# Another order for the opening and the first pass of a hybrid decoder layer: output weights, x tiles, block 2's in-projection and the pool map

### Which function is being tuned?

```python
def _layer(x, ...):
    h = _rmsnorm(x, norm_mix_g)
    proj = h @ w_in
    u, v = proj[..., :D_S5], proj[..., D_S5:]
    y_s5, new_re, new_im = _s5_mixer(u, ...)       # diagonal complex scan, Re(C h) + D u, GELU, GLU
    y_pool, new_pool = _pool_mixer(v, ...)         # trailing means (2, 4, 8, 16) minus the token, a map per group
    x = x + jnp.concatenate([y_s5, y_pool], axis=-1) @ w_out
    h = _rmsnorm(x, norm_ffn_g)
    y_ffn, new_conv = _conv_ffn(h, conv_buf, ffn_w_up, ffn_conv_w, ffn_conv_b, ffn_w_down)
    x = x + y_ffn
    return x, new_re, new_im, new_pool, new_conv
y_prompt = _rmsnorm(xp, norm_final_g)
```

### Which lines change?

Eight things move; the arithmetic stays. SyncE issues block 1's store to `um` ahead of the loads of x tiles 12 to 15. ScalarE copies block 1's u half ahead of its part of the cast to `T8m`, and runs one element of GELU early. The first half of `w_out` is loaded after block 0's `u8` has landed and ahead of four row-norm steps; the second half now also waits for block 0's `yg`. GpSimd's second halo copy and the sample's row norm stand ahead of that wait. The pool map of block 0 is split: two groups ahead of the sums from the states, two behind, and their evacuations likewise. The last two transposed tiles of block 2 come after block 1's chunk states. Block 2's in-projection makes m 4 to 7 first, then m 0 to 3.

```diff
@@ -291,9 +291,11 @@
         place[name] = len(ring)
         ring.extend([(freed_by, count)] * n)
 
+    nth_in = lambda b, m: (m + 4) % 8 if b == 2 else m
+
     def turns_in(b, ms):
         for m in ms:
-            turn(("i", b, m), s_iev, 8 * b + m + 1)
+            turn(("i", b, m), s_iev, 8 * b + nth_in(b, m) + 1)
 
     def turns_tr1(b, ts):
         for t in ts:
@@ -315,16 +317,17 @@
     turn(("k",), s_kd, 1, 2)
     turns_tr1(1, range(4))
     turns_in(1, range(8))
-    turns_tr1(2, range(4))
+    turns_tr1(2, (0, 1))
     turns_four("pm", 0, s_pev)
+    turns_tr1(2, (2, 3))
     for b in range(1, NBLK):
         if b < last:
-            turns_in(b + 1, range(4))
+            turns_in(b + 1, range(4, 8) if b == 1 else range(4))
         turns_four("gl", b - 1, s_mix)
         if b == last:
             turns_tr2(b - 2)
         if b < last:
-            turns_in(b + 1, range(4, 8))
+            turns_in(b + 1, range(4) if b == 1 else range(4, 8))
         if b == 2:
             turn(("gl", "s"), s_sth, 1, 2)
         if b == 1:
@@ -399,7 +402,7 @@
 
 
         def u_out(b):
-            e.wait_ge(s_iev, 8 * b + 4)
+            e.wait_ge(s_iev, 8 * b + (8 if b == 2 else 4))
             dst = um_d[b].rearrange("(j h) (x f) -> j x h f", j=T8, x=8)
             for j in range(T8):
                 e.dma_start(out=dst[j], in_=uJ[:, j, :, :].rearrange("p k c -> p (k c)")).then_inc(s_um, 16)
@@ -452,9 +455,9 @@
         e.wait_ge(s_kdo, 16)
         for j in range(T8):
             e.dma_start(out=T8s[:, j, :, :].rearrange("p g h -> p (g h)"), in_=kd_d[16 * (7 - j):16 * (7 - j) + 128, :]).then_inc(s_t8, 16)
+        u_out(1)
         for n in range(12, 16):
             x1_load(n)
-        u_out(1)
         u_in(1)
         y_out(0)
         y_in(0)
@@ -638,10 +641,10 @@
                             ins = e.matmul(y8(a, q), lhsT=C8[r, ri, q, :, :], rhs=Hb[r, ri, q, 0:CH], start=False, stop=(q % 8 == 7 and ri == 1), tile_position=(64 * a, 0))
                 ins.then_inc(s_y2)
 
-        def pool_map(b):
+        def pool_map(b, gs=range(4)):
             e.wait_ge(s_poolw, 16)
             e.wait_ge(s_pld, 4 * b + 4)
-            for g in range(4):
+            for g in gs:
                 take(("pm", b, g))
                 e.matmul(rb(("pm", b, g)), lhsT=pool_w[:, g, :], rhs=pooled[:, g, :], start=True, stop=True).then_inc(s_pm)
 
@@ -715,22 +718,24 @@
         within_chunks(0)
         norm1_tr(2, 0)
         norm1_tr(2, 1)
+        pool_map(0, (0, 1))
         from_states(0)
-        norm1_tr(2, 2)
-        norm1_tr(2, 3)
-        pool_map(0)
+        pool_map(0, (2, 3))
 
         for b in range(1, NBLK):
 
             chunk_states(b)
+            if b == 1:
+                norm1_tr(2, 2)
+                norm1_tr(2, 3)
             if b < last:
-                in_proj(b + 1, range(4))
+                in_proj(b + 1, range(4, 8) if b == 1 else range(4))
             gate_proj(b - 1)
             within_chunks(b)
             if b == last:
                 norm2_tr(b - 2)
             if b < last:
-                in_proj(b + 1, range(4, 8))
+                in_proj(b + 1, range(4) if b == 1 else range(4, 8))
             if b == 2:
                 e.wait_ge(s_syg, 1)
                 take(("gl", "s"), 2)
@@ -907,7 +912,7 @@
 
         def evac_in(b, ms):
             for m in ms:
-                e.wait_ge(s_i, 8 * b + m + 1)
+                e.wait_ge(s_i, 8 * b + nth_in(b, m) + 1)
                 if b > 0 and m == 0:
 
                     e.wait_ge(s_um, 128 * b)
@@ -921,11 +926,11 @@
                 else:
                     e.activation(out=v_sb[:, m - 4, 16:16 + BT], in_=src, func=AF.Copy).then_inc(s_iev)
 
-        def evac_pool(b):
+        def evac_pool(b, gs=range(4)):
             e.wait_ge(s_ps2, 1)
             if b >= 1:
                 e.wait_ge(s_op, 4 * b)
-            for g in range(4):
+            for g in gs:
                 e.wait_ge(s_pm, 4 * b + g + 1)
                 if b == 0 and g == 0:
                     e.wait_ge(s_kd, 1)
@@ -1053,13 +1058,14 @@
         normed1(6)
         evac_tr1(1, 1)
         normed1(7)
+        e.activation(out=thS[:, 0, 0:1], in_=stat[:, 63:64], func=AF.Gelu)
         evac_tr1(1, 2)
         evac_tr1(1, 3)
         for n in range(8, 12):
             square1(n)
+        evac_in(1, range(4))
         e.wait_ge(s_t8, 16 * T8)
         e.activation(out=T8m[:, 0::2], in_=T8s[:, :, 0::2, :].rearrange("p j g h -> p g j h"), func=AF.Copy).then_inc(s_t8a)
-        evac_in(1, range(4))
         normed1(8)
         normed1(9)
         evac_in(1, range(4, 8))
@@ -1068,18 +1074,22 @@
         evac_tr1(2, 1)
         normed1(11)
         gelu_y(0)
+        evac_pool(0, (0, 1))
         evac_tr1(2, 2)
         evac_tr1(2, 3)
-        evac_pool(0)
+        evac_pool(0, (2, 3))
         square1(SAMP1)
-        normed1(SAMP1)
 
         n3 = t1(3, 0)
         for b in range(1, NBLK):
-            if b + 2 <= last:
+            if b == 1:
+                evac_in(2, (4,))
+                normed1(SAMP1)
                 square1(n3)
+                evac_in(2, (5,))
                 square1(n3 + 1)
-            if b < last:
+                evac_in(2, (6, 7))
+            elif b < last:
                 evac_in(b + 1, range(4))
             if b == 2:
 
@@ -1096,7 +1106,7 @@
                 square1(n3 + 3)
                 normed1(n3)
             if b < last:
-                evac_in(b + 1, range(4, 8))
+                evac_in(b + 1, range(4) if b == 1 else range(4, 8))
             if b == 2:
                 e.wait_ge(s_sgl, 1)
                 e.activation(out=thS[:], in_=rb(("gl", "s"))[:, 0:4 * NS].rearrange("p (k n) -> p k n", k=4), func=AF.Tanh, scale=0.5).then_inc(s_sth)
@@ -1630,20 +1640,23 @@
         def inv2(b, t):
             inv_rms(17 + 4 * b + t, 128, s_sq2, 4 * b + t + 1, s_ra2, s_rs2)
 
+        e.wait_ge(s_kmm, 1)
+        e.wait_ge(s_u8, 16)
+        e.dma_start(out=w_out[:, 0:4, :], in_=k3(w_out_d)[:, 0:4, :]).then_inc(s_wout, 16)
         for n in range(8, 12, 2):
             inv1(n, 2)
-        e.wait_ge(s_kmm, 1)
-        e.dma_start(out=w_out[:, 0:4, :], in_=k3(w_out_d)[:, 0:4, :]).then_inc(s_wout, 16)
 
         e.wait_ge(s_t8, 16 * T8)
         e.tensor_copy(out=T8m[:, 1::2], in_=T8s[:, :, 1::2, :].rearrange("p j g h -> p g j h")).then_inc(s_t8m)
         halo(1)
+        halo(2)
+        inv1(SAMP1)
         e.wait_ge(s_t8m, 1)
         e.wait_ge(s_t8a, 1)
+        e.wait_ge(s_ygu, 16)
         e.dma_start(out=w_out[:, 4:8, :], in_=k3(w_out_d)[:, 4:8, :]).then_inc(s_wout, 16)
-        inv1(SAMP1)
         for b in range(1, NBLK):
-            if b < last:
+            if 1 < b < last:
                 halo(b + 1)
             if b + 2 <= last:
                 inv1(t1(b + 2, 0), 2)
```

### Where does the old version spend its time?

How to read it: one execution, slowest core, us unless ns; L and a number is a source line. 1 busy time by engine, 2 the same in 40 slices (tenths; PEclk the granted TensorE clock), 3 DMA queues, 4 the chain that set the end, 5 groups by cost and what they waited for, 6 DMA issues and landing times.

```text
span 730.7 us, 12304 instructions; the slowest of 8 cores (723.6 to 730.7 us)
## 1 busy us (share of the span) xinstructions
PE 654.6 (90%) x4464; PEld 317.2 (43%) x4464; DVE 475.3 (65%) x459; ACT 403.7 (55%) x613; POOL 186.9 (26%) x181
## 2 busy tenths in 40 slices
PE   0576658999888999999999999999999999999995
PEld 0343425555443444444444444444444444444442
DVE  6999849688891656677777777777777732243222
ACT  5996575664766856876767666676754111111111
POOL 2542310100220043444343432323233110000000
PEclk9987969999997999999999999999999999999998
DMA  8946846394883252755543532212100633234311
GB/s 242 340 94 176 148 132 194 113 261 153 185 252 114 94 178 72 173 127 113 119 116 89 123 94 70 86 60 87 58 1 0 209 126 107 90 116 148 115 58 57
DMA packets 38410, 92.99 MB, mean 127 GB/s; under 512 B 5456, under 2 KB 15552, under 8 KB 38320
## 3 DMA queue, kind: packets, MB, share of 16 engines
q1 hardware_dynamic: 32064, 80.52, 35.2%
q0 software_dynamic: 6288, 11.70, 9.1%
HBM read 78.60 MB, written 22.96 MB: 139 GB/s over the span
## 4 chain that ended last, share of the span: by engine, by line
PE 83%; DMA 6%; SPq 3%; ACT 3%; issue 2%; DVE 2%; POOL 0%; ACTq 0%; DVEq 0%; POOLq 0%
PE ps L825 42%; PE ps L874 21%; PE ps L666 5%; PE ps L593 5%; DMA um<-sb_uJ 2%; DMA sb_stg<-w_in 2%; PE ps L683 2%; PE ps L654 2%; SPq L405 2%; PE ps L572 1%; PE ps L802 1%; ACT sb_hT L906 1%; PE ps L608 1%; DMA sb_yg<-ym 1%; PE ps L827 1%
## 5 line engine op out<-in xcount | busy, mean ns | idle before, releaser
L825 PE MATMUL ps<-sb_h,sb_w_up 128*128 128x512 bf16 x1400 | 312.8, 378 | 0.2 <-ACT sb_h L996 0.2
L1387 DVE SCALAR_TENSOR_TENSOR sb_cvt<-ps,sb_vecs,sb_cvt 128x1023 f32<-128x1023 f32 (+1 forms) x88 | 112.8, 1282 | 84.9 <-ACT sb_cvt L1157 84.9
L825 PEld LDWEIGHTS ps<-sb_h,sb_w_up 128*128 128x128 bf16 x1400 | 112.1, 97 | 125.3 <-issue 1.3
L1157 ACT ACTIVATE sb_cvt<-ps,sb_vecs 128x1024 f32<-128x1024 f32 (+1 forms) x88 | 105.5, 1201 | 98.2 <-PE ps L827 52.5
L1674 POOL TENSOR_TENSOR sb_actT<-sb_cvt 128x1024 bf16<-128x1024 f32 (+1 forms) x44 | 103.6, 2356 | 193.6 <-DVE sb_cvt L1389 193.6
L874 PE MATMUL ps<-sb_w_dn,sb_actT 128*128 128x512 bf16 x704 | 152.3, 379 | 0.0
L1389 DVE SCALAR_TENSOR_TENSOR sb_cvt<-ps,sb_vecs,sb_cvt 128x1022 f32<-128x1022 f32 x88 | 112.8, 1282 | 9.2
L874 PEld LDWEIGHTS ps<-sb_w_dn,sb_actT 128*128 128x128 bf16 x704 | 68.7, 98 | 83.2 <-issue 0.4
L1587 POOL TENSOR_SCALAR sb_stae<-sb_stat 128x1 f32<-128x1 f32 (+2 forms) x43 | 16.6, 387 | 295.9 <-ACT sb_yo L1210 136.0
L1210 ACT ACTIVATE sb_yo<-sb_xd 128x1024 f32<-128x1024 f32 (+1 forms) x17 | 18.0, 1057 | 123.4 <-DVE sb_xd L1573 123.4
L983 ACT ACTIVATE sb_w_up<-sb_wsd,sb_vecs 128x256 bf16<-128x256 f32 x152 | 64.2, 497 | 0.3 <-DMA sb_wsd<-w_up 0.3
(11 more groups left out here) (229 smaller groups left out, 599.1 us busy)
## 6 DMA issues: line engine op xcount, KB each, us to landing
sb_wsd<-w_up SPq DMA_DIRECT2D x38, 512.0 KB, 3.9
sb_x<-x SPq DMA_DIRECT2D x22, 512.0 KB, 7.3
x<-sb_x SPq DMA_DIRECT2D x16, 512.0 KB, 5.3
sb_xd<-x SPq DMA_DIRECT2D x16, 512.0 KB, 4.3
y<-sb_yo SPq DMA_DIRECT2D x16, 512.0 KB, 2.9
sb_w_dn<-w_down POOLq DMA_DIRECT2D x22, 256.0 KB, 4.9
sb_stg<-w_in SPq DMA_DIRECT2D x8, 512.0 KB, 12.9
sb_x1b<-x SPq DMA_DIRECT2D x6, 512.0 KB, 8.3
```

Of the source, the lines that this page charges most:

```text
L825: ins = e.matmul(o[:, i * 512:(i + 1) * 512], lhsT=w, rhs=h2[2 * u + i][:, k, 0:512], start=(k == 0), stop=(k == 7))
L1157: e.activation(out=cvt[:, n % 2, gv, 0:1024 - c0], in_=bank(2 * pair(h), 2)[:, c0:1024], func=AF.Identity, scale=cw(ch, 2), bias=cb(ch)).t ...
L1387: STT(out=c1, in0=p1, scalar=cw(ch, 1), in1=c1, op0=ALU.mult, op1=ALU.add).then_inc(o.up(s_v))
```

### How long did it take before?

| | |
|---|---|
| time, median of 3 runs | 736.26 us (735.14 to 736.79) |
| profiled execution, its own time | 731.69 us |
| its span on the slowest core | 730.7 us |
| busy share of that span: TensorE, VectorE, ScalarE, GpSimd | 90%, 65%, 55%, 26% |
| one half of an in-projection (32 matmuls) without waits inside | 7.07 us |
| gate projection of a block (16 matmuls) | 3.62 us |
| GELU of block 0: table load, then four activations | 1.28 us, 2.07 us |
| first FFN matmuls | at 231.87 us |

### Did it help?

Run time went down by 0.63%.

The changed kernel takes 730.78 us (median of 10 runs, 728.11 to 733.55) against 735.78 us before, run beside it; the ratio is 0.9937 with a 95% interval of 0.9913 to 0.9961, some 4.6 us less. The profiled execution took 730.79 us, the median of its ten runs; its slowest core, core 7, has a span of 729.8 us. So the two traces lie closer together than the timed runs: the slowest core's span differs by 0.9 us, the median of the eight cores' spans by some 3 us (727.6 to 724.6).

A forecast was written before the change was run, and what follows sets the result against it. Bound by a DRAM round trip, not an engine: chunk states some 8 us earlier, about 3 us back, about 1 returned, gating 6 to 7 us earlier; 729.5 us predicted, range 725 to 734.5.

The forecast's parts named there:

- The round trip through DRAM (u half stored to um, read back as u8b) binds, and it gets shorter: Block 1's u half: store landed near 84 us instead of 94.65, chunk states some 8 us earlier than 100.62.
- The feared way to a slower kernel: Read of u8b crawls behind x tiles until about 99 us, late u half delays some 4 us: 739 us; slower 0.08.
- The x tiles behind the store help it land: Block 1's store to um: x tiles issued behind it, one of the reasons given for landing near 84 us, not 94.65.
- the read would pay for them: Read of u8b, behind about 1.5 MB of x tiles, taken as landed at about 92 us, not 88.
- The split pool map frees VectorE's pool step from 89.4 us: Block 0's pool map no longer needs ScalarE's work after the GELU, so VectorE can do its pool step from 89.4 us.
- About 3 us go back for the transposes: After block 1's chunk states: two tiles' transposes and copies now follow them, costing about 3 us.
- about 1 returns as the v half need not take the 8.25 us of the u half: Block 2's in-projection: v half first need not take the u half's 8.25 us, returning about 1 us.
- the gating of block 0 comes 6 to 7 us earlier: VectorE's gating step of 116.21 us comes 6 to 7 us earlier, and TensorE's chain behind it moves with it.
- The later u half of block 2 costs nothing: Block 2's u half, made later, has over 10 us of slack before block 2's states.

### Why was the prediction right, and where it missed?

The forecast was 729.5 us, from 725 to 734.5; measured were 730.78 us, ratio 0.9937 (0.9913 to 0.9961).

**The main cause.** Block 1's store to um was slow because two 1 MB loads of w_out, issued by GpSimd at 75.48 and 79.15 us, were in flight with it. GpSimd's timeline before, then after:

```profile
75.48 0.80 POOL L1636 DMA_DIRECT2D sb_w_out<-w_out  x1
79.15 0.75 POOL L1643 DMA_DIRECT2D sb_w_out<-w_out  x1 [0.79 <-issue]
```

```profile
60.31 0.74 POOL L1645 DMA_DIRECT2D sb_w_out<-w_out  x1 [14.59 <-DMA sb_u<-um]
102.41 0.83 POOL L1657 DMA_DIRECT2D sb_w_out<-w_out  x1
```

From the store's first issue to the issue of the read that waits for it, the median of the eight cores is 17.0 us before and 7.9 us after. It is 7.2 to 8.7 us in every other kernel run with the loads moved, and 19.6 us in the changed kernel with the loads put back, which took 743.23 us. Two parts of the change make use of this: w_out is loaded at other times, and ScalarE copies the u half ahead of its cast to T8m, so that the store doesn't wait for the T8s that the earlier w_out now slows. These two alone in the kernel before gave 729.44 us, ratio 0.9927 (0.9900 to 0.9953), as much as the whole change. W_out alone gave nothing (0.9991): the store was quick, but ScalarE stood 7.33 us in front of the cast and the store was issued some 5 us later.

The Trainium skill, page "DMA: Bandwidth & Descriptors", section "Issuing engines are not separate DMA queues", states that DMAs issued by ScalarE, SyncE or GpSimd run on the same 16 DMA engines and interleave. This case agrees: with GpSimd's loads of w_out beside it, SyncE's store took 17.0 and 19.6 us, without them 7.2 to 8.7.

**Step by step.**

- *The round trip through DRAM (u half stored to um, read back as u8b) binds, and it gets shorter*: right. The store, forecast landed near 84 us, had landed by 82.59; the chunk states of block 1, forecast some 8 us earlier than 100.62 on the slowest core, began at 92.53, and the median of the cores moved 6.0 us. Of the store's 11.96 us before, which the forecast counted from its last issue, 0.7 are that issue itself: from its end it was 11.3. The feared way to a slower kernel, a read that crawls until about 99 us, did not come.
- *The x tiles behind the store help it land* (one of the reasons that the forecast gave): wrong. With them ahead of the store again it landed 2.3 us behind its last issue, the read of u8b took 5.0 us instead of 9.7, and the kernel took 728.22 us, ratio 0.9894 (0.9830 to 0.9957). The x tiles were issued at 66 to 68 us, well before the store; w_out was what ran beside it. That the read would pay for them, landing at about 92 us, was right: 92.29 (82.59 + 9.70).
- *The split pool map frees VectorE's pool step from 89.4 us*: it came at 88.52 and brought nothing; VectorE then stood 3.68 us for the chunk states. With the pool map in one piece again, and the two tiles' transposes ahead of the chunk states, the kernel took 724.82 us, ratio 0.9861 (0.9811 to 0.9910), 5 to 6 us less than the change as it stands.
- *About 3 us go back for the transposes, about 1 returns as the v half need not take the 8.25 us of the u half; the gating of block 0 comes 6 to 7 us earlier*: this is the term that was mis-sized. From chunk states to gating it was 15.6 us on the slowest core and became 19.9, so 4.3 went back instead of 2: the in-projection began 3.8 us later behind the chunk states, and its group took 0.5 us more instead of 1 less. In the median 4.7 went back, and the gating moved 3.8 us on the slowest core and 1.3 in the median, not 6 to 7. In every kernel run with the split this stretch was 19 to 20 us, in every one without it 15.
  The 1 us had no ground. I took the 8.25 us for a wait on the u copies; the granted clock shows 0.50 and 0.53 there: TensorE had come out of 10 us without work, and in 103 to 105 us it did 7 matmuls against 11 at the upper level. The Trainium skill, page "TensorE: Matmul & The Clock Gate", section "Part 1: The HAM clock gate", states that "the default state is throttled, and activity releases the throttle"; the rows of the kernel before agree (0.50 after the idle time, 1.00 by 105 us). And a shorter group could have given little: VectorE's own work ended 0.32 us ahead of the gating on that core. In the changed kernel TensorE is what the gating waits for, and the v half took 8.75 us with the clock at 0.50 for a part of it; on a core that ran the group at 1.00, in 7.07 us, the stretch was still 18.3 us.
- *The later u half of block 2 costs nothing*: not contradicted. TensorE stands on no core in front of block 2's chunk states (147.15 us on the slowest). With the u half first again the kernel took 732.27 us, ratio 0.9962 (0.9938 to 0.9986), an interval that overlaps that of the change.

That the total came within 1.3 us of the forecast is in part luck, since the gating moved less than the forecast was added up from. The traces account for a part of the rest. The median core is 1.3 us earlier at the gating, 2.6 us at the first matmul with w_out (126.12 to 123.50), 2.8 us at the first FFN matmul and some 3 us at its last instruction. From the gating to that matmul a core needs 13.1 to 13.4 us where the granted clock was 1.00 throughout and 14.1 to 14.7 us where it was 0.88 to 0.91 in the mean; four cores of the kernel before were among the latter, and two of the changed one. Whether the change caused that is not shown. The whole 4.6 us cannot be followed in the two traces, as the execution profiled before took 4.1 us less than the median of its timed runs.

### What carries over to other kernels?

When a small store is slow, look at what all engines have in flight in its time, not only at its own queue; moving two bulk loads, one 15 us earlier and one 23 us later, made the store quick here, and the one reordering on the queue itself that was tried did not. Moving such a load pushes the cost to what it then runs beside, so look at that consumer too: only with the copies taken out from behind the cast did the gain arrive. Before pulling work out of a stretch in which an engine waits, ask whether the wait will still be there, and which engine the next step then waits for; two tiles' transposes that had cost nothing in the wait lengthened the way to the gating by 4 to 5 us once they stood behind it.

### What was not expected of the hardware?

A store of 8 pieces of 64 KB landed within 2.3 us of its last issue with 1.5 MB of x tiles issued 7 us ahead of it on the same queue, and 13.8 us behind it with 2 MB of w_out issued by another engine at the same time and the x tiles behind it. The 512 KB read issued right behind the x tiles took 9.70 us, against 5.0 with the x tiles ahead of the store. And the granted clock of the changed kernel fell while matmuls ran one behind the other: on core 7 it was 1.00 in 96 to 98 us and 0.50 in 100 to 102, after a stand of 2.03 us. On core 0 a stand of 2.53 us at the same place was followed by no fall.
